# A two-layer hybrid decoder trunk: the second chunk's keys, values and queries are projected among the first chunk's work

**Profiler page.** One profiled execution on the slowest core, in us unless ns is written; L12 is line 12 of the kernel. 1 busy time (PEld: TensorE's weight loads), 2 busy tenths in 40 slices (PEclk: granted clock), 3 DMA queues, 4 the chain that ended last, 5 costly groups with the idle time before them and its releaser, 6 DMA issues.

```text
span 1352.9 us, 27144 instructions; the slowest of 8 cores (1342.6 to 1352.9 us)
## 1 busy us (share of the span) xinstructions
PE 1120.9 (83%) x8496; PEld 503.6 (37%) x8496; DVE 924.5 (68%) x1212; ACT 920.6 (68%) x1487; POOL 590.1 (44%) x556
## 2 busy tenths in 40 slices
PE   2677967987887666889888998999899889987797
PEld 1333432333434334334334343343343433432243
DVE  2444364355364324489998998998999989989833
ACT  2767353364354422588898888988988989889833
POOL 2000252062051402365565555655655655556556
PEclk9899998998989878799999999999999999989799
DMA  9961630440340651520020020200200200050023
GB/s 200 182 120 48 140 115 32 95 134 6 70 144 11 203 97 47 125 32 1 2 33 1 2 33 1 33 1 2 33 1 2 33 1 1 2 175 13 1 94 156
DMA packets 58233, 82.02 MB, mean 61 GB/s; under 512 B 15568, under 2 KB 44496, under 8 KB 58096
## 3 DMA queue, kind: packets, MB, share of 16 engines
q1 hardware_dynamic: 40640, 61.06, 15.3%
q0 software_dynamic: 17456, 19.24, 9.7%
HBM read 70.04 MB, written 20.45 MB: 67 GB/s over the span
## 4 chain that ended last, share of the span: by engine, by line
PE 37%; ACT 19%; DVE 16%; issue 14%; POOL 5%; DMA 5%; SPq 2%; ACTq 1%; DVEq 0%; POOLq 0%
PE ps L670 6%; DVE arena L1416 6%; PE ps L839 6%; PE ps L832 5%; ACT ps L1172 4%; ACT arena L1157 4%; DMA arena<-w 4%; ACT arena L1166 3%; PE ps L926 3%; PE ps L938 3%; SPq L467 2%; PE ps L915 2%; POOL arena L645 2%; PE ps L892 2%; DVE arena L1278 2%
## 5 line engine op out<-in xcount | busy, mean ns | idle before, releaser
L625 POOL TENSOR_TENSOR arena<-arena 128x512 f32<-128x512 f32 (+1 forms) x296 | 372.7, 1259 | 320.5 <-DVE arena L1406 245.3
L1416 DVE TENSOR_TENSOR arena<-arena,ps 128x1024 bf16<-128x1024 f32 (+1 forms) x296 | 355.5, 1201 | 17.1 <-ACT ps L1172 14.1
L1157 ACT ACTIVATE arena<-ps 128x1024 f32<-128x1024 f32 x288 | 292.4, 1015 | 0.7 <-PE ps L898 0.7
L1406 DVE SCALAR_TENSOR_TENSOR arena<-arena 128x512 f32<-128x512 f32 (+1 forms) x296 | 229.7, 776 | 39.6 <-ACT arena L1157 34.5
L1172 ACT ACTIVATE ps<-ps 128x512 f32<-128x512 f32 (+1 forms) x296 | 170.8, 577 | 81.5 <-PE ps L915 45.8
L839 PE MATMUL ps<-arena 128*128 128x512 bf16 (+1 forms) x832 | 202.8, 370 | 11.9 <-DMA arena<-w 10.1
L670 PE MATMUL ps<-arena 128*128 128x512 bf16 (+3 forms) x840 | 171.6, 351 | 26.9 <-DVE arena L1269 7.9
L1166 ACT ACTIVATE arena<-arena 128x512 bf16<-128x512 f32 x288 | 178.9, 621 | 0.5 <-POOL arena L625 0.4
L938 PE MATMUL ps<-arena 128*64 128x256 bf16 x1152 | 133.8, 292 | 25.5 <-DVE arena L1416 17.2
L915 PE MATMUL ps<-arena 128*128 128x512 bf16 x288 | 113.1, 393 | 22.5 <-ACT arena L1166 22.2
L1213 DVE SCALAR_TENSOR_TENSOR arena<-ps,arena 128x512 f32<-128x512 f32 x66 | 46.5, 746 | 120.0 <-POOL arena L553 80.9
(11 more groups left out here) (131 smaller groups left out, 1391.5 us busy)
## 6 DMA issues: line engine op xcount, KB each, us to landing
arena<-x SPq DMA_DIRECT2D x32, 512.0 KB, 5.2
arena<-w POOLq DMA_DIRECT2D x13, 1024.0 KB, 15.9
hd<-arena SPq DMA_DIRECT2D x17, 512.0 KB, 2.9
arena<-hd SPq DMA_DIRECT2D x16, 512.0 KB, 10.1
out<-arena SPq DMA_DIRECT2D x16, 512.0 KB, 2.7
arena<-arena SPq DMA_DIRECT2D x32, 135.0 KB, 4.0
arena<-wout POOLq DMA_DIRECT2D x2, 2048.0 KB, 28.8
x1d<-arena SPq DMA_DIRECT2D x12, 256.0 KB, 2.9
```

The lines of the kernel that those rows point to most:

```text
L625: e.tensor_tensor(out=sx[g % 2][0:p, :, 0:w], in0=e_sb[g % 4][0:p, :, 0, 0:w], in1=e_sb[g % 4][0:p, :, 1, 0:w], op=ALU.add).then_inc(s_s, 1)
L1157: e.activation(out=e_sb[g % 4], in_=zs.rearrange('p (s r q) -> p s r q', s=2, r=2), func=AF.Exp).then_inc(s_e, 1)
L1406: e.scalar_tensor_tensor(out=eb[0:p, :, 1, 0:w], in0=eb[0:p, :, 0, 0:w], scalar=1.0, in1=eb[0:p, :, 1, 0:w], op0=ALU.add, op1=ALU.mult).th ...
L1416: e.tensor_tensor(out=out, in0=e_sb[g % 4][0:p, :, :, 0:w], in1=X.unsqueeze(2).to_broadcast([p, 2, 2, w]), op=ALU.mult).then_inc(s_a, 1)
```

**Old kernel.**

| what | value |
|---|---|
| time, median of 3 runs | 1357.07 us (1353.09 to 1402.66) |
| profiled execution: span of the slowest core | 1352.9 us |
| spans of the 8 cores | 1342.6 to 1352.9 us |
| busy share of the span: TensorE, VectorE, ScalarE, GpSimd | 83%, 68%, 68%, 44% |
| first TensorE work | 18.12 us |
| TensorE busy in 0 to 20, 20 to 40, 40 to 60 us | 1.01, 11.76, 11.82 us |
| TensorE busy in 60 to 80, 80 to 100, 100 to 120 us | 16.58, 14.12, 15.28 us |
| ScalarE busy in 40 to 60, 80 to 100, 100 to 120 us | 15.21, 15.36, 15.61 us |
| granted TensorE clock in 40 to 60, 60 to 80, 80 to 100 us | 0.83, 1.00, 1.00 |
| DMA share in 20 to 40, 60 to 80, 80 to 100 us | 1.04, 1.07, 0.44 |

**Computes.**

```python
D_MODEL, BATCH, SEQ, DEPTH = 1024, 8, 2048, 2
N_META, BLOCK, META_PAD, HEAD_DIM, SWA_WINDOW, CONV_WIDTH = 16, 128, 112, 64, 128, 31
...
def apply_rope(x, pos):
    half = x.shape[-1] // 2
    inv = ROPE_THETA ** (-jnp.arange(half, dtype=jnp.float32) / half)
    ang = pos.astype(jnp.float32)[:, None] * inv[None, :]
    cos = jnp.cos(ang)[None, :, None, :]
    sin = jnp.sin(ang)[None, :, None, :]
    xf = x.astype(jnp.float32)
    x1, x2 = xf[..., :half], xf[..., half:]
    return jnp.concatenate([x1 * cos - x2 * sin, x2 * cos + x1 * sin], axis=-1).astype(x.dtype)
...
def sliding_window_sink_attention(q, k, v, sinks):
    # blocks of 128 queries; keys: the meta block, the block before, the block itself
    ...
    s = jnp.einsum('bnqgrd,bnkgd->bngrqk', qb, kk).astype(jnp.float32) * scale
    ...
    p = jax.nn.softmax(jnp.concatenate([s, sink], axis=-1), axis=-1)[..., :-1]
    o = jnp.einsum('bngrqk,bnkgd->bnqgrd', p.astype(v.dtype), vv)
    return o.reshape(b, lp, SWA_HEADS, HEAD_DIM)[:, META_PAD:]
...
def swa_conv_mixer(h, pos, w_in, sinks, conv_w, conv_b, ln_g, ln_b, w_pw2, w_out):
    b, l, _ = h.shape
    q, k, v, g_a, glu_in, g_b = _split(h @ w_in, AB_SPLITS)
    q = apply_rope(q.reshape(b, l, SWA_HEADS, HEAD_DIM), pos)
    k = apply_rope(k.reshape(b, l, SWA_KV_HEADS, HEAD_DIM), pos)
    v = v.reshape(b, l, SWA_KV_HEADS, HEAD_DIM)
    a = sliding_window_sink_attention(q, k, v, sinks).reshape(b, l, SWA_WIDTH) * jax.nn.silu(g_a)
    u = glu_in[..., :CONV_CHANNELS] * jax.nn.sigmoid(glu_in[..., CONV_CHANNELS:])
    c = jax.nn.silu(layer_norm(causal_depthwise_conv(u, conv_w, conv_b), ln_g, ln_b))
    c = (c @ w_pw2) * jax.nn.silu(g_b)
    return jnp.concatenate([a, c], axis=-1) @ w_out

def stick_breaking_mixer(h, w_in, w_out):
    b, l, _ = h.shape
    q, k, v, g = _split(h @ w_in, SB_SPLITS)
    shp = (b, l, SB_HEADS, HEAD_DIM)
    o = stick_breaking_attention(q.reshape(shp), k.reshape(shp), v.reshape(shp))
    return (o.reshape(b, l, SB_WIDTH) * jax.nn.silu(g)) @ w_out
...
def reference(x, meta_tokens, ...):
    ...
    h = jnp.concatenate([meta, x], axis=1)
    pos = jnp.arange(h.shape[1])
    for layer in range(DEPTH):
        i = layer // 2
        mixer = swa_conv_mixer if layer % 2 == 0 else stick_breaking_mixer
        h = h + rms_norm(mixer(rms_norm(h, pre_norm[i]), ...), post_norm[i])
    return h[:, N_META:]
```

**Modification.** The attention of the first four blocks moves from slot 22 to slot 32. The transposes of blocks 4 to 7 move up between the first chunk's keys, values and queries; the second chunk's keys and values follow at slots 14 and 15, and its four queries go one by one after each pair b, a of the first chunk's gated units. Rotations alternate between two pairs of buffers, the second pair and the second chunk's tables lying in memory that is used otherwise only later. The load of the small vectors comes before that of block 3, and ScalarE and VectorE wait for the vectors after their first work on the blocks instead of ahead of it. The load of `rows` comes later.

```diff
--- before.py
+++ after.py
@@ -88,7 +88,8 @@
     return PAD if c == 0 else 0
 
 
-ATT0 = 22
+ATT0 = 32
+SECOND_KVQ = 14
 
 
 def slot_conv(c):
@@ -118,7 +119,7 @@
 def main_chunk(it, s, kind):
 
 
-    if it < 0 and s >= ATT0 and kind in ('k', 'V', 'q'):
+    if it < 0 and s >= SECOND_KVQ and kind in ('k', 'V', 'q'):
         return 1
     return 0 if it == 0 and s < 4 and kind == 'gb' else it + 1
 
@@ -173,7 +174,7 @@
 def nslots(it):
 
     if it < 0:
-        return 34
+        return ATT0 + 12
     return slot_out(it) + 2 * CH[it][1] if it < NCH else 11
 
 
@@ -184,12 +185,11 @@
     kvq = [('k', 0), ('V', 0)] + [('q', i) for i in range(4)]
     units = [(x, i) for i in range(4) for x in 'ba']
     if it < 0:
-        for t, item in enumerate([('T', b) for b in range(4)] + kvq + units + [('ga', i) for i in range(4)]):
+        order = [('T', b) for b in range(4)] + kvq[:2] + [('T', 4), ('T', 5), kvq[2], ('T', 6), kvq[3], ('T', 7), kvq[4], kvq[5]] + kvq[:2]
+        for i in range(4):
+            order += [('b', i), ('a', i), ('q', i)]
+        for t, item in enumerate(order + [('ga', i) for i in range(4)]):
             slots[t].append(item)
-        for k in range(4):
-            slots[11 + 2 * k].append(('T', 4 + k))
-        for t, item in zip([0, 1, 3, 5, 7, 9], kvq):
-            slots[ATT0 + t].append(item)
     elif it < NCH - 1:
         if it == 0:
             for i in range(4):
@@ -334,6 +334,9 @@
         ropeB = A.f32(512)
         zn = [ropeA, ropeB]
         cs = A.f32(2 * 512).rearrange('p (k n) -> p k n', k=2)
+        cact_w = cact.rearrange('p k n -> p (k n)').bitcast(F32)
+        rope_bufs = [(ropeA, ropeB), (cact_w[:, 0:512], cact_w[:, 512:1024])]
+        rope_cs = [cs, rows.rearrange('p (k n) -> p k n', k=2)] + [cs] * 3
         masks = A.bf16(256)
         hres = [A.f32(D) for _ in range(3)]
         xsecond = ustack.rearrange('p g n -> p (g n)')[:, 0:8 * D].bitcast(F32).rearrange('p (b n) -> p b n', b=4)
@@ -385,6 +388,7 @@
         d_xin = [sem('d_xin%d' % i) for i in range(2)]
         d_hl = [sem('d_hl%d' % i) for i in range(3)]
         d_hs = [sem('d_hs%d' % i) for i in range(3)]
+        d_cs1 = sem('d_cs1')
         d_us = sem('d_us')
         d_x1s = [sem('d_x1s%d' % i) for i in range(2)]
         d_x1l = [sem('d_x1l%d' % i) for i in range(3)]
@@ -453,6 +457,9 @@
 
             def load_tables(c):
                 b0, nb, lo, nt = dims(c)
+                if c == 1:
+                    e.dma_start(out=rope_cs[1][:, :, 0:nt], in_=rope3[:, :, b0 * 128:b0 * 128 + nt]).then_inc(d_cs1, 16)
+                    return
                 sp_.wait_ge(s_rope, 5 * c)
                 e.dma_start(out=cs[:, :, 0:nt], in_=rope3[:, :, b0 * 128:b0 * 128 + nt]).then_inc(d_cs, 16)
 
@@ -467,22 +474,25 @@
                         e.dma_start(out=ustack[32 * s:32 * s + 32, q:16:4, 0:nt - lo + 28],
                                     in_=ubuf[32 * q:32 * q + 32, :, s:s + nt - lo + 28]).then_inc(d_us, 16)
 
-            for b in (1, 2, 3, 0):
+            for b in (1, 0, 2):
                 load_x(b)
             e.dma_start(out=vecs, in_=vecs_d).then_inc(d_vecs, 16)
+            load_x(3)
             load_tables(0)
             for b in range(4, 8):
                 sp_.wait_ge(s_xs, b - 3)
                 load_x(b)
-            e.dma_start(out=rows, in_=rows_d[:, R_GPOST0:R_GPOST0 + D]).then_inc(d_rows, 16)
+            load_tables(1)
             for it, s in ITS:
                 for b in ahead(it, s, 0):
                     if b in (4, 5):
                         load_x(b + 4)
                     elif b >= 8:
                         load_x(b + 2)
-                if in_slot(it, s - 1, 'q', 3) and main_chunk(it, s - 1, 'q') < NCH - 1:
+                if in_slot(it, s - 1, 'q', 3) and 0 < main_chunk(it, s - 1, 'q') < NCH - 1:
                     load_tables(main_chunk(it, s - 1, 'q') + 1)
+                    if main_chunk(it, s - 1, 'q') == 1:
+                        e.dma_start(out=rows, in_=rows_d[:, R_GPOST0:R_GPOST0 + D]).then_inc(d_rows, 16)
                 if it < NCH - 1 and in_slot(it, s - 1, 'a', 3):
                     shift_copies(it + 1)
                 for c, k, off in out_blocks(it, s):
@@ -1048,11 +1058,12 @@
             def turn(c, r, bk):
 
                 n = dims(c)[3] - dims(c)[2]
+                turned = rope_bufs[(5 * c + r) % 2][1]
                 ac.wait_ge(s_pk if r == 0 else s_pq, c + 1 if r == 0 else 4 * c + r)
-                ac.wait_ge(s_radd, 5 * c + r)
+                ac.wait_ge(s_radd, 5 * c + r - 1)
                 for q in range(4):
                     src = 32 * (q ^ 1)
-                    m_ = e.activation(out=ropeB[32 * q:32 * q + 32, 0:n], in_=bank(bk)[src:src + 32, 0:n], func=AF.Copy)
+                    m_ = e.activation(out=turned[32 * q:32 * q + 32, 0:n], in_=bank(bk)[src:src + 32, 0:n], func=AF.Copy)
                 m_.then_inc(s_turn, 1)
 
             def main_work(it, s, kind, i):
@@ -1081,10 +1092,10 @@
                     ac.wait_ge(s_mixc, 4 * c)
                     e.activation(out=gbT[:, i, lo:nt], in_=bank(bk)[:, 0:nt - lo], func=AF.Silu).then_inc(s_gb, 1)
 
+            for b in range(4):
+                square(b)
             ac.wait_ge(d_vecs, 16)
             e.activation(out=esink, in_=vecs[:, V_SINK:V_SINK + 4], func=AF.Exp).then_inc(s_esink, 1)
-            for b in range(4):
-                square(b)
             for it, s in ITS:
                 if attention_slot(it, s):
                     n, part = attention_slot(it, s)
@@ -1258,20 +1269,24 @@
 
                 n = dims(c)[3] - dims(c)[2]
                 lo = lo_of(c)
-                dv.wait_ge(d_cs, 16 * (c + 1))
-                dv.wait_ge(s_radd, 5 * c + r)
+                if c == 1:
+                    dv.wait_ge(d_cs1, 16)
+                else:
+                    dv.wait_ge(d_cs, 16 * max(c, 1))
                 dv.wait_ge(s_cact, 4 * (c - 1) if c >= 2 else 0)
                 if c < 2:
-
+                    cosines, (straight, turned) = rope_cs[c], rope_bufs[(5 * c + r) % 2]
+                    dv.wait_ge(s_radd, 5 * c + r - 1)
                     dv.wait_ge(s_turn, 5 * c + r + 1)
                     dv.wait_ge(s_zk, 1)
-                    e.tensor_tensor(out=ropeA[:, 0:n], in0=bank(bk)[:, 0:n], in1=cs[:, 0, lo:lo + n], op=ALU.mult)
-                    e.tensor_tensor(out=ropeB[:, 0:n], in0=ropeB[:, 0:n], in1=cs[:, 1, lo:lo + n], op=ALU.mult).then_inc(s_rope, 1)
+                    e.tensor_tensor(out=straight[:, 0:n], in0=bank(bk)[:, 0:n], in1=cosines[:, 0, lo:lo + n], op=ALU.mult)
+                    e.tensor_tensor(out=turned[:, 0:n], in0=turned[:, 0:n], in1=cosines[:, 1, lo:lo + n], op=ALU.mult).then_inc(s_rope, 1)
                     dv.wait_ge(s_rope, 5 * c + r + 1)
 
                     dst = kT[:, 512 * c + lo:512 * c + lo + n] if r == 0 else qTs[c][:, r - 1, lo:lo + n]
-                    e.tensor_tensor(out=dst, in0=ropeA[:, 0:n], in1=ropeB[:, 0:n], op=ALU.subtract).then_inc(s_radd, 1)
+                    e.tensor_tensor(out=dst, in0=straight[:, 0:n], in1=turned[:, 0:n], op=ALU.subtract).then_inc(s_radd, 1)
                     return
+                dv.wait_ge(s_radd, 5 * c + r)
                 e.tensor_tensor(out=ropeA[:, 0:n], in0=bank(bk)[:, 0:n], in1=cs[:, 0, lo:lo + n], op=ALU.mult)
                 for q in range(4):
                     src = 32 * (q ^ 1)
@@ -1329,8 +1344,9 @@
 
             e.memset(xin[0], 0.0).then_inc(s_zx, 1)
             e.memset(hres[0], 0.0).then_inc(s_zh, 1)
+            scale_block(0)
+            scale_block(1)
             dv.wait_ge(d_vecs, 16)
-            scale_block(0)
             for it, s in ITS:
                 if attention_slot(it, s):
                     n, part = attention_slot(it, s)
@@ -1384,12 +1400,12 @@
                             gained(xnT1[:, :, b * 128 - PAD:(b + 1) * 128 - PAD], bk, V_GPRE1).then_inc(s_xn1, 1)
                 for kind, i in MAIN[it][s]:
                     main_work(it, s, kind, i)
-                for b in ahead(it, s, 1):
+                for b in ahead(it, s, 2 if it < 0 else 1):
                     scale_block(b)
-                if it < 0 and 12 <= s < 28:
+                if it < 0 and 16 <= s < 32:
 
                     dv.wait_ge(d_cst, 16)
-                    g = s - 12
+                    g = s - 16
                     w = V_CW + 8 * g
                     e.scalar_tensor_tensor(out=cw[:, g, :, :], in0=id32.unsqueeze(1).to_broadcast([128, 8, 32]), scalar=0.5,
                                            in1=vecs[:, w:w + 8].unsqueeze(2).to_broadcast([128, 8, 32]), op0=ALU.mult,
```

**After the run.** The kernel now needs 1.2% more time.

The changed kernel took 1370.56 us (median of 5 runs, 1367.31 to 1372.64); the kernel before took 1354.21 us on the same chip. The ratio is 1.0116, 95% interval 1.0099 to 1.0133, so the change costs about 16 us. (One run of before here, at 1402.66 us, and three of the twenty that were timed beside the experiments were disturbed and are left out of the ratios.) The direction was forecast, but the measured time lies above both the 1361 us and the upper bound of 1369 us.

The account below looks back on a forecast made before the run. Until the convolution, chains between TensorE, ScalarE and VectorE over two banks were taken to bind. Attention 18 us later less 12.5 us saved gave 5.5 us lost, taken as 4 us: 1361 us, between 1351 and 1369 us.

Parts of the forecast that it names:

- The kernel before is bound until the convolution by chains over two banks: Until the convolution at 109.00 us, chains between TensorE, ScalarE and VectorE over two banks bind, not TensorE's work.
- The early loads and the later wait for the vectors buy nothing: At the start: transposes begin sooner, but the first query still waits for its weights at about 37.3 us.
- A query holds its bank about 4.1 us: Ahead of the attention: a query's bank comes free only after turn and products, about 4.1 us after its matmuls.
- The first gated unit starts at about 58.5 us: New order from 37.3 us, q0 through V, puts the first gated unit at about 58.5 us instead of 50.28 us.
- A round takes 7.3 us; four rounds and four gates take 36 us: Rounds b, a, q: 4.1 us waiting, 1.4 us for a, 1.9 us for q; TensorE has 4.8 us of work.
- The attention needs 20 us without the projections, 12.5 us less than before: Attention to convolution: without turns, values' copy and projections, its own chain takes an estimated 20 us instead of 32.7 us.
- The sum is 5.5 us lost, of which 4 us is taken, for overlap: Up to the convolution: 18 us later attention less 12.5 us saved; 4 us taken in case overlap was judged pessimistically.
- The kernel ends at 1361 us: Whole kernel: predicted 1361 us, between 1351 and 1369 us, with chance 0.97 of staying within 2%.
- Everything behind the convolution moves with it: After the convolution: all later work shifts by the convolution's loss, taken as 4 us.
- the start of the attention at 94.5 us: Four rounds and four gates end at about 94.5 us, where the attention began at 76.28 us: 18 us later.

**Why the prediction had the direction and missed the size.**

The main cause, shown: the new order puts a query after every second gated item, and all of them go through two PSUM banks in turn. A query's bank is held through ScalarE's turn (2.39 us) and VectorE's two products, and the item after next needs it. So TensorE waits 2.73 us in each round of three items, although it has 4.6 us of work (at the full clock) in the 7.3 to 9 us that the round takes. With four banks in place of two, and nothing else changed, the kernel went from 1370.56 us to 1343.91 us; with the old order put back and all else kept it took 1353.75 us, the same as before (1354.45 us); and the kernel before gained only about 2 us from four banks (1352.51 us). Part of what the waits cost is the clock: with the two banks kept and the waits filled with matmuls that nobody reads, the changed kernel took 1363.41 us, 7.15 us less. The Trainium skill, page "PSUM — Partial Sum Buffer", section "Summary: rules for kernel authors", says to evacuate promptly; the changed kernel shows what a slow evacuation costs over two banks, 2.73 us of waiting in each round. No run here made the evacuation itself faster.

Point by point, each step of the prediction in a few words and then what was measured:

- **The kernel before is bound until the convolution by chains over two banks.** The two banks are the smaller part of it: with four banks the kernel before took 1352.51 us, about 2 us less.
- **The early loads and the later wait for the vectors buy nothing.** Right, for the first query. The first transpose began at 13.07 us instead of 18.12 us, and the first query at 38.03 us instead of 37.29 us, after a 4.63 us wait for weights.
- **A query holds its bank about 4.1 us.** Right. In the changed kernel a query's turn began at 77.99 us and the next user of its bank at 81.92 us, 3.9 us later, the figure that was taken from the trace of before.
- **The first gated unit starts at about 58.5 us.** It started at 63.49 us, 5.0 us later. This term was mis-sized: it counted each projection at the full clock. The first query took 2.82 us for 8 matmuls where about 1.5 us was assumed, the third 2.84 us, the second chunk's key 3.57 us instead of 1.91 us. These three alone are 4.3 us; 0.7 us more is the later start. The granted clock was 0.64 from 38 to 50 us and 0.78 from 50 to 63 us.
- **A round takes 7.3 us; four rounds and four gates take 36 us.** They took 38.9 us (63.49 to 102.42 us). The second step that was mis-sized, for the same reason: two of the rounds took 8.9 and 9.0 us, their 24 matmuls 6.17 and 6.28 us instead of 4.61 us, with a granted clock of 0.82 and 0.81. That the chain was right and the clock was what was missed is shown by the run in which extra matmuls filled TensorE's waits: its later rounds took 7.34 us, rounds and gates together 35.7 us (59.99 to 95.70 us), and its attention began at 95.70 us where 94.5 us was predicted.
- **The attention needs 20 us without the projections, 12.5 us less than before.** It took 20.0 to 20.9 us on seven cores of the changed kernel, so the estimate was good, though no row stood behind it. On the slowest core it took 22.8 us, with a granted clock of 0.75. The saving was 13.4 us between the medians of the eight cores, and 9.9 us between the two slowest.
- **The sum is 5.5 us lost, of which 4 us is taken, for overlap.** Taking off 1.5 us had no row behind it and went the wrong way. On the slowest cores the loss at the convolution was 16.25 us: the first gated unit 5.0 us, the rounds 2.9 us and the attention 2.8 us above what the sum had.
- **The kernel ends at 1361 us.** These 4 us were added to 1357.07 us, the median of three runs of which one was disturbed; over five runs it is 1354.21 us. The loss was forecast at 4 us and measured at 16.35 us; that the times lie only 9.6 us apart is luck.
- **Everything behind the convolution moves with it.** Right: 13.15 us at the convolution and 13.0 us in the span between the medians of the eight cores, 16.25 us at the convolution of the slowest cores and 16.35 us in the kernel's time.

The step that failed was to put the start of the attention at 94.5 us, with the matmuls that stand between waits priced at the duration they have at the full clock; it started at 102.42 us, 7.9 us later. With these 7.9 us the sum of 5.5 us would have been 13.4 us, and between the medians of the eight cores the convolution came 13.15 us later; the 1.5 us taken off for overlap added to the miss. The trace of before already had the other price: at 42.28 us its 8 matmuls took 2.50 us, and the granted clock from 40 to 60 us was 0.83. A forecast that moves more waits in front of TensorE has to ask which of the two levels the groups between them will get. The Trainium skill, page "TensorE: Matmul & The Clock Gate", section "A second HAM failure mode: psum-queue depth-cycling", describes a kernel whose cycling through PSUM banks leaves short idle spells between groups of matmuls, so that the clock swings between its two levels; the changed kernel's rounds of 6.17, 6.28 and 4.61 us for equal work agree with it.

Why did moving the projections out of the attention not pay? In neither place was TensorE short of time (busy for 21.72 of 32.7 us in the attention stage of the kernel before, for 4.6 us in each round of 7.3 to 9 us in the changed kernel). In the old place the projections ran while ScalarE and VectorE did the attention, which uses six other banks; the turns lengthened ScalarE's list there, and without them the stage shrank by 13.4 us (9.9 us between the slowest cores). In the new place they cost 26.1 us as long as there were two banks. With four banks the attention began at 76.49 us, as early as before, and the convolution 11.2 us earlier (97.81 us instead of 109.00 us); the kernel took 1343.91 us, some 10 us less than before. How much of that is the order's own is not shown, for the old order was not run with four banks and the second pair of buffers together. Each of the two alone gave it 2 us or less, so some 8 us for the order is an estimate, which takes the two to add up.

**What to carry to other kernels.**

When items are reordered over a small ring of buffers, work out the new period as the longest hold of a buffer plus the work of its users, not as the busy time of an engine; if the slow holder has become every third item, give the ring more buffers before judging the order. Look for buffers that stand empty in that stage: here banks 4 and 5 were free until the attention's third block. Where a change puts waits between short groups of matmuls, price these groups at the lower clock level too, from the rows where they already run after a wait. And before a difference between two traces is explained, look at all cores: here the slowest cores gave 9.9 us for a saving that was 13.4 us between the medians.

**What was not expected of the hardware.**

Extra matmuls whose result nobody reads made the kernel 7.15 us faster (1370.56 to 1363.41 us), as the granted clock from 73 to 91 us rose from about 0.82 to 1.00 on the slowest core. A group of 8 matmuls of 400 columns took 1.51 us at the upper level and 2.82 us at the lower. And equal work ran at different clocks on the cores of one execution: the attention stage of the changed kernel took 20.0 to 20.9 us on seven cores, at a granted clock of 0.84 to 0.91, and 22.8 us at 0.75 on the eighth. Which core gets the lower level in which group stays open.
